# AdaLN's early blocks by output halves, and the first two value products split by contraction

## What was changed

The early `ada_w` blocks are cut another way: a block now holds 256 rows of the contraction and 512 outputs, so that four blocks give the first half of the outputs and four the second; their bytes are the same. The two queues get the blocks in another order, and three of the shift blocks are loaded between the first slots of the stream. TensorE forms the first half of the shift and of the scale, then goes to the value products, which are split by contraction (chunks 0 to 3, then 4 to 7), and the other four shift blocks and the other half of the scale's columns stand between their parts. Weights of the stream are in the order in which they are now used. VectorE and ScalarE follow in two halves, and ScalarE rounds the first slots after the first four chunks of `u` instead of before them. The second token half of the second value product accumulates in another bank than before.

```diff
-ADA_BY_POOL_QUEUE = ((1, 0), (1, 1), (1, 3), (1, 4), (1, 5), (1, 6), (1, 7), (0, 5), (0, 7))
-ADA_BY_SP_QUEUE = ((1, 2), (0, 0), (0, 1), (0, 2), (0, 3), (0, 4), (0, 6))
-SHIFT_BEFORE_SCALE = 5
+ADA_BY_POOL_QUEUE = tuple((1, c) for c in range(8)) + ((0, 6),)
+ADA_BY_SP_QUEUE = ((0, 0), (0, 1), (0, 2), (0, 3))
+ADA_LAST = ((0, 4), (0, 5), (0, 7))
...
-            for r in range(4):
+            for r in range(3):
                 load(r, r)
+                load_ada_early(*ADA_LAST[r])
+            load(3, 3)
...
-            for k in range(SHIFT_BEFORE_SCALE):
-                shift_block(k)
-            pe.wait_ge(scale_summed, KD)
-            done(ada_columns(claim("ada1"), 1, 0), "ada1")
-            for k in range(SHIFT_BEFORE_SCALE, KD):
-                shift_block(k)
-            project_tokens(["vsw0", "vsw1"], KD, u_parts, 256, ready=lambda i: pe.wait_ge(u_ready, ROW_X * KD + i + 1))
-            project_tokens(["vsb0", "vsb1"], KD, u_parts, 512)
+            def shift_chunk(c):
+                half, two = divmod(c, 4)
+                pe.wait_ge(ada_early_full[0, c], 16)
+                name = f"ada0{'ab'[half]}"
+                ps = bank(name) if two else claim(name)
+                for e in range(2):
+                    ins = mm(ps[:, :], c_spread[:, 2 * two + e, :], ada_early[0, c][:, e * 512:(e + 1) * 512],
+                             two == 0 and e == 0, two == 3 and e == 1)
+                if two == 3:
+                    done(ins, name)
+            def scale_columns(half):
+                pe.wait_ge(scale_summed, 8 * half + 8)
+                name = f"ada1{'ab'[half]}"
+                ps = claim(name)
+                for i in range(4 * half, 4 * half + 4):
+                    ins = mm(ps[:, i:i + 1], ada_acc[:, 1, i * P:(i + 1) * P], half_column[:, :], True, True)
+                done(ins, name)
+            for c in range(4):
+                shift_chunk(c)
+            scale_columns(0)
+            vsw, vsb = ["vsw0", "vsw1"], ["vsb0", "vsb1"]
+            value_tokens(vsw, range(4), 256)
+            shift_chunk(4)
+            value_tokens(vsb, range(2), 512)
+            shift_chunk(5)
+            shift_chunk(6)
+            scale_columns(1)
+            shift_chunk(7)
+            value_tokens(vsb, range(2, 4), 512)
+            value_tokens(vsw, range(4, KD), 256)
+            value_tokens(vsb, range(4, KD), 512)
...
             row_inv("x_ss", 0)
-            ahead("x_ss", HALVES)
             for i in range(KD):
+                if i == 4:
+                    ahead("x_ss", 4)
...
+            for chunk in range(5):
+                scale_chunk(chunk)
+            scale_half(0)
+            scale_chunk(5)
             shift_half(0)
-            for i in range(KD):
-                if i == 2:
-                    shift_half(1)
-                if i == 4:
-                    ahead("x_ss", 2)
...
+            ahead("x_ss", 1)
+            for i in range(4):
+                low_part_of_u(i)
+            scale_chunk(6)
+            scale_chunk(7)
+            ahead("x_ss", 2)
+            scale_half(1)
+            ahead("x_ss", 3)
+            shift_half(1)
+            ahead("x_ss", 4)
+            for i in range(4, KD):
+                low_part_of_u(i)
```

More of the change, by code:

```diff
@@ L109, in stream_chunks @@
     half = [span(k * P) for k in range(4)]
[L110 to L113, removed]
+    for some in (range(4), range(4, KD)):
+        for k in some:
+            out.append(("w_in", span(k * P), span(C_VS)))
+            out.append(("w_in", span(k * P), span(C_VW)))
+        for k in some:
+            for j in range(4):
+                out.append(("w_in", span(k * P), span(C_VB + j * P)))
     stationary("w_in", span(C_GA), full)
@@ L267, in proj_names @@
     out = ["x_ss"]
-    out += ["vsw0", "vsw1", "vsb0", "vsb1", "mem_ss", "ga", "bias", "kc", "vc", "ks", "kw"]
+    out += ["vsw0", "vsw1", "vsb0", "mem_ss", "ga", "bias", "kc", "vc", "ks", "kw"]
     out += [f"qa{b}" for b in range(4)] + [f"kb{b}" for b in range(4)] + [f"qb{b}" for b in range(4)]
@@ L294, in attn_names @@
 def attn_names():
-    out = ["ada1", "ada0a", "ada0b"]
+    out = ["ada1a", "ada0a", "ada1b", "ada0b"]
     out += [f"ss_{n}" for n in ("ks", "kw", "qa0", "qa1", "qa2", "qa3")]
@@ L319, in long_names @@
 def long_names():
-    out = [f"sbo{b}" for b in range(4)] + [f"nsao{b}" for b in range(4)] + ["x1_ss", "x2_ss", "x3_ss"]
+    out = ["vsb1"] + [f"sbo{b}" for b in range(4)] + [f"nsao{b}" for b in range(4)] + ["x1_ss", "x2_ss", "x3_ss"]
     out += [f"mlao{b}" for b in range(4)] + [f"memo{b}" for b in range(4)] + ["x4_ss"]
@@ L456, in build @@
         spare += [flat(wide[:, 4 * i:4 * i + 4, :]) for i in range(6)]
-        ada_early = dict(zip(ADA_BY_POOL_QUEUE + ADA_BY_SP_QUEUE, spare))
+        ada_early = dict(zip(ADA_BY_POOL_QUEUE + ADA_BY_SP_QUEUE + ADA_LAST, spare))
         c_spread = flat(mem_k[:, :, :]).rearrange("p (k c) -> p k c", c=P)
@@ L808, in _, with value_tokens @@
             pe.wait_ge(c_spread_ready, 1)
-            for k in range(SHIFT_BEFORE_SCALE):
-                shift_block(k)
-            pe.wait_ge(scale_summed, KD)
-            done(ada_columns(claim("ada1"), 1, 0), "ada1")
-            for k in range(SHIFT_BEFORE_SCALE, KD):
-                shift_block(k)
-            project_tokens(["vsw0", "vsw1"], KD, u_parts, 256, ready=lambda i: pe.wait_ge(u_ready, ROW_X * KD + i + 1))
-            project_tokens(["vsb0", "vsb1"], KD, u_parts, 512)
+            for c in range(4):
+                shift_chunk(c)
+            scale_columns(0)
+            def value_tokens(names, blocks, width):
+                ps = [bank(n) if blocks[0] else claim(n) for n in names]
+                for i in blocks:
+                    chunk = at["chunk"]
+                    w_hi, w_lo = take(width // P)
+                    pe.wait_ge(u_ready, ROW_X * KD + i + 1)
+                    for t in range(TT):
+                        at_t = slice(t * P, (t + 1) * P)
+                        ins = mm(ps[t][:, 0:width], R(u[:, i, at_t]), w_hi, i == 0)
+                        if t == 0:
+                            give_back(ins, chunk)
+                        mm(ps[t][:, 0:width], R(u[:, i, at_t]), w_lo)
+                        ins = mm(ps[t][:, 0:width], R(u_lo[:, i, at_t]), w_hi, stop=i == KD - 1)
+                        if i == KD - 1:
+                            done(ins, names[t])
+            vsw, vsb = ["vsw0", "vsw1"], ["vsb0", "vsb1"]
[9 more added lines that the diff above has]
+            value_tokens(vsb, range(4, KD), 512)
             ps = claim("mem_ss")
@@ L1820, in _, with scale_chunk @@
             v.tensor_scalar(half_bias[:, :], cols[:, AT["b_gate_2"]:AT["b_gate_2"] + 24], 0.5, None, ALU.mult).then_inc(half_bias_ready, 1)
[L1821 to L1828, removed]
+            def scale_chunk(chunk):
+                half, two = divmod(chunk, 4)
+                acc = ada_acc[:, 1, half * 512:(half + 1) * 512]
+                dve.wait_ge(ada_early_full[1, chunk], 16)
+                for e in range(2):
+                    w, c = ada_early[1, chunk][:, e * 512:(e + 1) * 512], c_act[:, 1, 2 * two + e:2 * two + e + 1]
+                    if two == 0 and e == 0:
+                        v.tensor_scalar(acc, w, c, None, ALU.mult).then_inc(scale_summed, 1)
+                    else:
+                        dve.wait_ge(scale_summed, 2 * chunk + e)
+                        v.scalar_tensor_tensor(out=acc, in0=w, scalar=c, in1=acc, op0=ALU.mult, op1=ALU.add).then_inc(scale_summed, 1)
             def shift_diagonal(half):
@@ L1837, in shift_diagonal, with scale_half, low_part_of_u @@
                 step(v.tensor_reduce(out=mod[:, 4 * half:4 * half + 4], in_=kept, axis=AX.X, op=ALU.add))
[L1839 to L1845, removed]
-            for i in range(KD):
-                if i == 4:
[L1848 to L1851, removed]
+            def scale_half(half):
+                name, at = f"ada1{'ab'[half]}", slice(4 * half, 4 * half + 4)
+                scale = mod[:, 8:16][:, at]
+                full(dve, name)
+                free(v.scalar_tensor_tensor(out=scale, in0=bank(name)[:, at], scalar=1.0, in1=ada_bias(1)[:, at],
+                                            op0=ALU.add, op1=ALU.add), name)
+                evacuated(dve, name)
+                step(v.tensor_tensor(scale, scale, gains("norm1_g")[:, at], ALU.mult))
+                dve.wait_ge(row_rinv_ready, ROW_X + 1)
+                for i in range(4 * half, 4 * half + 4):
+                    v.scalar_tensor_tensor(out=u_lo[:, i, :], in0=x[:, i, :], scalar=mod[:, 8 + i:9 + i], in1=row_rinv[:, :],
+                                           op0=ALU.mult, op1=ALU.mult).then_inc(u_normed, 1)
+            def low_part_of_u(i):
+                dve.wait_ge(u_rounded, ROW_X * KD + i + 1)
+                v.scalar_tensor_tensor(out=R(u_lo[:, i, :]), in0=u_lo[:, i, :], scalar=mod[:, i:i + 1], in1=R(u[:, i, :]),
```

(20 more changed lines are left out.)

## The program it belongs to

```python
mod = jax.nn.silu(c) @ ada_w[layer] + ada_b[layer]
shift1, scale1, gate1, shift2, scale2, gate2 = [m[:, None, :] for m in jnp.split(mod, 6, axis=-1)]
u = rms_norm(h, norm1_g[layer]) * (1 + scale1) + shift1
z = u @ w_in[layer]
q_a, kc, vc, ksl, vsl, kwn, vwn, g_a, q_b, k_b, v_b, m_a, m_b = jnp.split(z, split_at, axis=-1)
```

## Baseline

| what | value |
|---|---|
| median of 3 executions | 1101.41 us (1098.65 to 1102.22) |
| profiled execution | 1100.42 us, span 1098.6 us |
| TensorE busy | 1070.3 us (97%) |
| VectorE busy | 808.4 us (74%) |
| ScalarE busy | 614.8 us (56%) |
| rounding of one slot on ScalarE (line 1293) | 1055 ns |
| split of one slot on VectorE (line 1720) | 1225 ns |
| addition of one early scale block on VectorE (line 1828) | 1.28 us |
| half of the shift on VectorE (lines 1834 to 1857) | 33.43 to 35.03 us |

### One profiled run, no edit

The page is one execution under the profiler, slowest core; times in us unless marked ns, Lnnn a source line. Parts: engine busy times, 40 slices in busy tenths (PEclk is TensorE's granted clock), DMA queues, the critical chain, the costliest instruction groups (busy, mean ns, idle before and its releaser), DMA issues.

```text
span 1098.6 us, 19059 instructions
## 1 busy us (share of the span) xinstructions
PE 1070.3 (97%) x6974; PEld 969.1 (88%) x6974; DVE 808.4 (74%) x1394; ACT 614.8 (56%) x1129; POOL 56.7 (5%) x85
## 2 busy tenths in 40 slices
PE   6899998999999999999999998999999999999998
PEld 3699998899898888888888888999999998888887
DVE  5877878866698865558888776666876878888853
ACT  2675756645655554556555446688655357555532
POOL 4012110000010000000000001000000001000000
PEclk9999999999999999999999999999999999999999
DMA  9979773345586666656666664545444555666663
GB/s 355 326 269 331 287 220 110 112 145 179 165 288 192 185 184 187 189 176 192 192 191 189 187 188 144 156 144 163 135 135 121 155 171 172 190 190 191 191 192 116
DMA packets 58506, 208.94 MB, mean 190 GB/s; under 512 B 7055, under 2 KB 8591, under 8 KB 57912
## 3 DMA queue, kind: packets, MB, share of 16 engines
q1 hardware_dynamic: 51320, 180.00, 53.7%
q0 software_dynamic: 7104, 27.81, 7.1%
HBM read 204.62 MB, written 3.16 MB: 189 GB/s over the span
## 4 chain that ended last, share of the span: by engine, by line
PE 85%; DMA 5%; ACT 4%; DVE 4%; issue 1%; SPq 1%; POOL 0%; DVEq 0%; ACTq 0%; POOLq 0%
PE bank L649 85%; DMA ring<-in_stream 3%; ACT body L1472 1%; DVE ring_rounded L1720 1%; DMA body<-bias_rows 1%; ACT rounded_rounded L1293 1%; PE bank L922 1%; DMA ada_ring<-in_ada 0%; SPq L604 0%; DVE ada_acc L1790 0%; ACT body_rounded L1342 0%; ACT turned L1329 0%; DVE body_rounded L1764 0%; ACT turned L1355 0%; ACT body L1484 0%
## 5 line engine op out<-in xcount | busy, mean ns | idle before, releaser
L649 PE MATMUL bank<-u_rounded,rounded_rounded 128*128 128x256 f32 (+1 forms) x2184 | 554.6, 332 | 4.7 <-ACT u_rounded L1342 2.2
L1720 DVE TENSOR_TENSOR ring_rounded<-ring,rounded_rounded 128x1024 fp32r<-128x1024 f32 x326 | 397.0, 1225 | 138.7 <-ACT rounded_rounded L1293 132.5
L649 PE MATMUL bank<-u_rounded,ring_rounded 128*128 128x256 f32 x1528 | 429.1, 281 | 0.0
L1293 ACT ACTIVATE rounded_rounded<-ring 128x1024 fp32r<-128x1024 f32 x326 | 343.2, 1055 | 140.3 <-PE bank L649 117.0
L649 PEld LDWEIGHTS bank<-u_rounded,rounded_rounded 128*128 128x128 f32 x2184 | 372.5, 191 | 48.4 <-issue 3.9
L649 PE MATMUL bank<-body_rounded,rounded_rounded 128*128 128x256 f32 (+1 forms) x1248 | 336.6, 339 | 1.2 <-DVE body_rounded L2025 1.2
L649 PEld LDWEIGHTS bank<-u_rounded,ring_rounded 128*128 128x128 f32 x1528 | 291.1, 191 | 0.1
L649 PE MATMUL bank<-body_rounded,ring_rounded 128*128 128x256 f32 x928 | 260.4, 281 | 0.0
L649 PEld LDWEIGHTS bank<-body_rounded,rounded_rounded 128*128 128x128 f32 x1248 | 216.3, 190 | 29.3 <-DVE body_rounded L2025 1.6
L649 PEld LDWEIGHTS bank<-body_rounded,ring_rounded 128*128 128x128 f32 x928 | 176.0, 190 | 0.0
L1532 ACT ACTIVATE part<-bank 128x256 f32<-128x256 f32 x65 | 25.1, 385 | 83.9 <-PE bank L649 83.9
(11 more groups left out here) (283 smaller groups left out, 974.8 us busy)
## 6 DMA issues: line engine op xcount, KB each, us to landing
ring<-in_stream SPq DMA_DIRECT2D x328, 512.0 KB, 3.6
ada_ring<-in_ada POOLq DMA_DIRECT2D x35, 512.0 KB, 5.9
body<-in_ada SPq DMA_DIRECT2D x7, 512.0 KB, 14.9
body<-in_ada POOLq DMA_DIRECT2D x4, 512.0 KB, 15.9
mem_parts_kept<-body_rounded POOLq DMA_DIRECT2D x2, 1024.0 KB, 8.3
body_rounded<-mem_parts_kept POOLq DMA_DIRECT2D x2, 1024.0 KB, 7.1
x<-in_x_t SPq DMA_DIRECT2D x2, 512.0 KB, 6.1
body<-in_mem_t SPq DMA_DIRECT2D x2, 512.0 KB, 10.8
```

What stands on the lines that cost most here:

```text
L649: return nc.tensor.matmul(out, lhs, rhs, start=start, stop=stop, skip_group_check=True)
L1293: a(R(slot_round(q)), slot_weights(n), ACT.Copy).then_inc(slot_rounded, 1)
L1720: v.tensor_tensor(R(w), w, R(slot_round(q)), ALU.subtract).then_inc(slot_split, 1)
```

## On the chip

Change in run time: +0.9%.

The changed kernel takes 1111.18 us (median of 5 executions, 1110.45 to 1113.39) against 1102.01 us before (median of 5): the ratio is 1.009, with a 95% interval of 1.0076 to 1.0104, so it is slower by 8.4 to 11.5 us. (The ratios here are those recorded with the runs, each with its interval; they are not quotients of the medians, which give 1.0083 here.) The profiled execution took 1111.18 us with a span of 1109.5 us.

What follows compares the result with a forecast made beforehand. TensorE was taken as the limit from the first value product on; 8.1 us moved work plus 2.1 waits less 4.4 earlier start gave 5.8 later, memory rows perhaps adding 1, gaps giving some back: 1106.5 us, range 1101.5 to 1110.5.

Steps and rivals of the forecast that it cites:

- The first value product should start near 32 us: Opening, TensorE: the half scale stands at 22.2 us and the first value product starts near 32 instead of 36.4, 4.4 sooner.
- The steps between: From half scale to first product: VectorE normalises, adds, shifts (1.6 us); ScalarE adds (1.7), rounds slot 0 (1.1); split (1.2), low part (0.5).
- 8.1 us of shift products and columns: Behind the first value product's start: four shift blocks (7.2 us at full clock) and half of the columns (0.9) move there.
- 1.6 us for slot 2: TensorE waits about 1.6 us after the last shift block, behind the second normalisation (2.1) and the split of slot 2 (1.2).
- 0.5 for the second half of the low parts of the input: Second TensorE wait among the value products: 0.5 us for the second low parts.
- The four terms: Up to the end of the value products: 8.1 us moved work, waits of 1.6 and 0.5, less 4.4 for the earlier start.
- may add 1: Behind the last shift block: the memory rows, now loaded after it, may add 1 us.
- Gaps downstream of 1 to 2 us: Later in the kernel: gaps of 1 to 2 us may give some of the loss back.
- The strongest way to the other side: Opening: loads arrive sooner, first half starts near 27 us (9.4 earlier), both waits vanish, clock stays full; 1098.6 us.
- The 1.5 us: TensorE after the opening, in the faster case: idle for less long, it keeps its full clock, saving about 1.5 us.

## Afterwards

### Why the prediction was too small

The prediction was 1106.5 us, 5 us over the 1101.41 it started from, with 1110.5 as its upper end; the change measured 1111.18 us, 9.2 us over the kernel before by medians. Its direction was right, its size was half.

The main cause of the measured outcome is in two parts of like size. Shift work that had been done while TensorE waited anyway was moved behind the start of the value products, which ended 6.1 us later (61.17 for 55.03 us). And the transfers that wait for the last shift block, the memory rows and behind them the next slot of weights, began at 47.90 us instead of 33.34, so that TensorE waited 3.84 us for the sum of the squares of the memory rows, and ran the next projection for 5.27 us instead of 3.14. With the memory rows loaded 16 us sooner and nothing else changed the loss halved (ratio 1.0044 for 1.009); with three of the four moved shift products put back into the idle time it fell to 1.003; with both, and the squares taken ahead of the first value product's output, it was gone by the medians (0.9991, interval 0.9970 to 1.0012). The squares in that place added nothing to the early load alone (1.0043 for 1.0044).

Point by point (a slot is 512 KB of weights, which ScalarE rounds and VectorE splits before TensorE uses it):

- The first value product should start near 32 us, 4.4 us sooner. It started at 32.65, 3.7 sooner, and at 31.78 in a second trace of the same kernel. The steps between held: TensorE's columns for the first half of the scale ended at 22.9 us (22.2 estimated), and the idle time of 9.71 us before the first product is the chain of normalising, shifting, rounding slot 0 and splitting it.
- 8.1 us of shift products and columns should move behind the start. They took 7.5 (37.20 to the next product at 38.52, and 41.66 to 47.87), a little less.
- TensorE should wait 1.6 us for slot 2 and 0.5 for the second half of the low parts of the input. It waited 1.47 and 0.25. Right.
- Together 5.8 us were forecast up to the end of the value products, and 6.1 came. The four terms as measured give 5.5 (7.5 and 1.7 less 3.7). The other 0.6 us lie in the value products themselves: the first took about 7.5 us for 7.7, and the second, now in three parts, about 11.7 for 11.0. The second value product was reckoned at 10.9 us from a row that shows 10.47, and ran from 44.06 to 55.03 us in the kernel before; as its length stands on both sides, the sum doesn't depend on it.
- The step that failed: the memory rows, loaded after the last shift block, were said to "may add 1". This term was not worked out by its chain, and it measured 3.84 us of waiting and 2.5 of slower products behind it (0.4 in the sum of the squares, 2.1 in the next projection). What it left out is that the next slot of weights, slot 6, is in the same queue behind the same wait. In the changed kernel ScalarE stood idle 3.75 us for slot 6, rounded it at 58.26, and only then turned to the squares at 59.85, though the memory rows had landed by about 55.1. With the memory rows loaded early ScalarE rounds that slot without a wait, starts the squares at 55.71, and TensorE doesn't wait for them. No run moved slot 6 alone, so that it, and not the memory rows, sets the wait rests on the trace.
- Gaps downstream of 1 to 2 us might give some back. The changed kernel is 12.5 us late at the end of the projection behind the squares (70.91 for 58.42), 11.6 us at the run of products that started at 120.64 us, and 10.9 at the end of the span. So 1.6 us came back, as allowed.
- The strongest way to the other side had the first half start near 27 us. The loads came as their places in the queues say, and the first product needed VectorE and ScalarE after them. The 1.5 us that it gave for a clock kept full are not borne out for the kernel before either. In the trace of it with late loads the first value product had the full clock from its start, and still took 7.69 us to the start of the second (37.30 to 44.99), as at the low clock (36.37 to 44.06), because it then waited 0.68 and 0.32 us for VectorE. In the changed kernel with three shift products put back the full clock did save about 1.3 us.

That the places in the queues tell the landing holds in the trace of the kernel before: shift blocks that alternate with the other queue's scale blocks were taken at 16.70, 19.27, 21.82 and 24.39 us, 2.56 us apart, at 410 GB/s in all. The Trainium skill (DMA: Bandwidth & Descriptors, section "Issuing engines are not separate DMA queues") says that transfers of different issuing engines run on the same 16 DMA engines and interleave; the trace agrees.

That a late load can stop work whose own data is there was shown by the kernel before with only its loads made late, which took 1.0047 of the kernel before: slot 5, whose transfer was issued between 17.20 and 24.18 us, was rounded at 54.01, behind two waits for memory rows, and TensorE stood still 4.45 us. The Trainium skill (Perfetto Trace Analysis, section "Tensor Engine Instruction (MATMUL, LD_WEIGHTS)") calls the execution queues of ScalarE and VectorE strict FIFO; in this trace, too, ScalarE took its work in order.

What stays open: with the memory rows early, the squares in front and three shift products put back, the trace still starts its later products 3.55 us after the kernel before, while the medians (1104.86 and 1104.28 us) show next to no difference. The trace is of the slowest of ten executions, 1108.24 us, and the run of 260 products from there took 36.13 us for 34.53 at a granted clock of 0.96 (120 to 160 us); why it was slower the runs don't show.

### What to carry to other kernels

Before work is moved to a later place, look up every wait that hangs on its completion, the DMA queues' waits above all: a load that frees up with it moves too, and so does everything behind it in the same queue, here a weight slot that had nothing to do with it. Work that runs while an engine must wait anyway is free; the same work woven behind the first product costs its full length, and here the engine's lower clock after the idle time besides, so it is worth moving only if more than that is won in front (here 3.7 us were won for 7.5). A small term that is waved through as "may add 1" deserves the same chain of durations as the large ones.

### What the runs showed of the hardware

TensorE's clock was lower after some idle stretches, and this was paid for in the next products. In the changed kernel it was granted at 1.00 until the half columns at 22 us, the engine then stood idle 9.71 us, and the first products of 256 columns came 0.21 us apart until about 36.2 us and 0.12 after it; the same 0.21 came after the 3.84 us of waiting, until about 70.3 us. The two paces are those of the granted levels of 1.2 and 2.4 GHz. The Trainium skill (TensorE: Matmul & The Clock Gate, section "Part 1: The HAM clock gate (the "warmup" mystery)") names these two states; these rows agree.

Not every idle stretch did it. In the kernel before, 3.06 us of idle time were followed by products 0.21 us apart until 39.3 us; with only the loads made late, 3.04 us at the same place were followed by products 0.12 us apart from the first on. The program is the same up to there, so the clock differs from one execution to another. It cost nothing at that place: the second value product started 7.69 us after the first in both, since at the full clock the products waited for VectorE.

```profile
37.30 0.36 PE L649 MATMUL bank<-rounded_rounded,u_rounded 128*128 128x256 f32 x1 [3.04 <-DVE u_rounded L1867]
37.50 0.28 PE L649 MATMUL bank<-ring_rounded,u_rounded 128*128 128x256 f32 x1
...
39.65 0.39 PE L649 MATMUL bank<-rounded_rounded,u_rounded 128*128 128x256 f32 x1 [0.68 <-DVE u_rounded L1867]
...
41.67 0.35 PE L649 MATMUL bank<-rounded_rounded,u_rounded 128*128 128x256 f32 x1 [0.32 <-DVE u_rounded L1867]
```

The last 1045 products took 181.54 us in the kernel before and 184.99 in the kernel with the early load, both without a gap:

```profile
913.88 181.54 PE bank L649 x1045
```

```profile
919.27 184.99 PE bank L654 x1045
```

Of the eight traces five show 181.5 us and three 184.99, and the changed kernel shows both, one in each of its two traces. Rows of one stretch, 1040 to 1070 us, of the kernel before and then of that with the early load:

```profile
1040.00:1070.00 30.00, 30.00 (x175) 26.24 (x174) 16.34 (x20) 11.66 (x11) 0.00 (x0) 1.00 0.65 188
```

```profile
1040.00:1070.00 30.00, 30.00 (x171) 26.06 (x170) 18.12 (x24) 12.40 (x14) 0.00 (x0) 1.00 0.62 183
```

The granted clock is 1.00 in both, and yet 175 products fit into 30 us in one and 171 in the other, 2% fewer, in a stretch that no edit touches. As one kernel shows both, it isn't the edits. The runs don't show what makes the difference. It is 3.4 us in one trace, about a third of the effect studied here, and a reason to compare traces at a point near the edit as well as at the end.
